# Order of the rounding, the squaring and the turned sums in the residual additions of a two-block network

### What is the reference?

```python
def _rmsnorm(x, g):
    xf = x.astype(jnp.float32)
    y = xf * lax.rsqrt(jnp.mean(xf * xf, axis=-1, keepdims=True) + EPS)
    return (y * g.astype(jnp.float32)).astype(x.dtype)

def _swiglu(x, w_gate, w_up, w_down):
    return (jax.nn.silu(x @ w_gate) * (x @ w_up)) @ w_down

def _layer(x, ...):
    x = x + MACARON * _swiglu(_rmsnorm(x, ffn1_norm), ffn1_w_gate, ffn1_w_up, ffn1_w_down)
    h = _rmsnorm(x, mix_norm)
    ...
    x = x + jnp.concatenate([y_a, y_b, y_c], axis=-1) @ w_out
    x = x + MACARON * _swiglu(_rmsnorm(x, ffn2_norm), ffn2_w_gate, ffn2_w_up, ffn2_w_down)
    return x
```

### What was edited?

In `residual` on ScalarE, the rounding into `gxh` stands ahead of the wait for the sum of squares and of the squaring. `turn_hi` of a pair moves from the next even tile (behind its `gxh`) to the end of the odd tile that closes the pair, and so ahead of the next tile's `ahead`. `turn_hi` of the last pair stays where it was, behind the first work of the next stage. On VectorE, `turn_lo` moves from the end of the even tile to the place between its addition to x and its `gxl`. No instruction is added or taken away.

```diff
@@ scalar_program, residual @@
             act.wait_ge(*S.at("xs", i, m))
+            if i < F_STAGE[5]:
+                act.activation(seq(M.gxh, m), seq(M.x, m), ACT.Copy, scale=gain(m)).then_inc(*S.tick("gxh", i, m))
             act.wait_ge(*S.at("acc", i, m - 1))
             act.activation(M.sq[:, :], seq(M.x, m), ACT.Square).then_inc(*S.tick("sq", i, m))
-            if i < F_STAGE[5]:
-                act.activation(seq(M.gxh, m), seq(M.x, m), ACT.Copy, scale=gain(m)).then_inc(*S.tick("gxh", i, m))
...
             if i + 1 in F_STAGE:
                 f = F_STAGE.index(i + 1)
                 if m % 2 == 0:
-                    if m:
-                        turn_hi(f, m // 2 - 1)
                     take_gain(f, m // 2)
+                elif m < KD - 1:
+                    turn_hi(f, m // 2)
@@ vector_program, residual @@
+            if i + 1 in F_STAGE and m and m % 2 == 0:
+                turn_lo(F_STAGE.index(i + 1), m // 2 - 1)
             dve.wait_ge(*S.at("gxh", i, m))
             dve.scalar_tensor_tensor(seq(M.gxl, m), seq(M.x, m), gain(m), seq(M.gxh, m).bitcast(F32), ALU.mult,
                                      ALU.subtract).then_inc(*S.tick("gx", i, m))
...
-            if i + 1 in F_STAGE:
-                f = F_STAGE.index(i + 1)
-                if m % 2:
-                    turn_parts(f, m // 2)
-                elif m:
-                    turn_lo(f, m // 2 - 1)
+            if i + 1 in F_STAGE and m % 2:
+                turn_parts(F_STAGE.index(i + 1), m // 2)
```

### What did one profiled run look like?

One profiled execution on the slowest core, in us unless ns is written; L12 is line 12 of the kernel. 1 busy time (PEld: TensorE's weight loads), 2 busy tenths in 40 slices (PEclk: granted clock), 3 DMA queues, 4 the chain that ended last, 5 costly groups with the idle time before them and its releaser, 6 DMA issues. The chain is left out here.

```text
span 3150.9 us, 47707 instructions
## 1 busy us (share of the span) xinstructions
PE 3119.1 (99%) x18912; PEld 2783.9 (88%) x18912; DVE 1874.8 (59%) x2519; ACT 1484.3 (47%) x2243; POOL 1589.0 (50%) x814
## 2 busy tenths in 40 slices
PE   9999999999999999999999999999999999999999
PEld 8999888899989998888999877888999788889998
DVE  7545467754665654577564577557645786475553
ACT  6434433543454444335453455545434575454443
POOL 5666533666656655434665533226656112256654
PEclk9999999999999999999999999999999999999999
DMA  4323322332223322322332232322323223323322
GB/s 153 117 94 108 119 78 75 108 118 97 108 94 108 112 104 94 112 81 83 118 108 95 89 94 81 121 92 104 120 94 108 89 95 125 104 94 114 108 103 72
DMA packets 93292, 322.28 MB, mean 102 GB/s; under 512 B 10512, under 2 KB 14992, under 8 KB 93072
## 3 DMA queue, kind: packets, MB, share of 16 engines
q1 hardware_dynamic: 87680, 312.07, 28.7%
q10 hardware_dynamic: 5392, 7.17, 0.7%
HBM read 316.05 MB, written 2.10 MB: 101 GB/s over the span
## 5 line engine op out<-in xcount | busy, mean ns | idle before, releaser
L2943 POOL TENSOR_TENSOR wlo<-raws,whi 128x1024 fp32r<-128x1024 f32 x417 | 1094.5, 2632 | 1084.6 <-ACT whi L1119 1084.3
L1119 ACT ACTIVATE whi<-raws 128x1024 fp32r<-128x1024 f32 x470 | 491.4, 1052 | 409.0 <-PE bank L427 318.1
L423 PE MATMUL bank<-f_hh,whi 128*128 128x512 f32 x904 | 353.5, 391 | 7.9 <-ACT whi L1119 7.9
L424 PE MATMUL bank<-f_hl,whi 128*128 128x512 f32 x904 | 353.2, 391 | 0.0
L2955 POOL TENSOR_TENSOR f_hl<-f_u,f_hh 128x512 fp32r<-128x512 f32 x132 | 177.6, 1345 | 162.3 <-ACT f_hh L1212 162.3
L423 PE MATMUL bank<-gxh,whi 128*128 128x512 f32 x584 | 230.5, 395 | 11.4 <-DVE gxl L2023 11.4
L561 PE MATMUL bank<-gxh,whi 128*128 128x256 f32 x944 | 236.8, 283 | 0.7 <-ACT f_c L1236 0.7
L2940 POOL TENSOR_TENSOR f_sl<-raws,f_sh 128x512 fp32r<-128x512 f32 x118 | 153.5, 1300 | 165.6 <-ACT f_sh L1229 165.4
L561 PE MATMUL bank<-f_th,whi 128*128 128x256 f32 x944 | 236.7, 283 | 0.0
L562 PE MATMUL bank<-f_tl,whi 128*128 128x256 f32 x944 | 236.7, 283 | 0.0
L562 PE MATMUL bank<-f_tl,f_sh 128*128 128x256 f32 x944 | 236.7, 283 | 0.0
(11 more groups left out here) (515 smaller groups left out, 7914.1 us busy)
## 6 DMA issues: line engine op xcount, KB each, us to landing
raws<-stream SPq DMA_DIRECT2D x588, 512.0 KB, 3.3
xa_mem<-memT ACTq DMA_DIRECT2D x2, 1024.0 KB, 6.4
m_dk<-decay ACTq DMA_DIRECT2D x2, 514.0 KB, 4.6
x<-xT ACTq DMA_DIRECT2D x4, 256.0 KB, 5.5
x<-xT SPq DMA_DIRECT2D x4, 256.0 KB, 6.9
outT<-x SPq DMA_DIRECT2D x2, 512.0 KB, 3.0
m_ct<-cos ACTq DMA_DIRECT2D x2, 256.0 KB, 2.7
m_sn<-sin ACTq DMA_DIRECT2D x2, 256.0 KB, 3.4
```

The costliest lines, as they stand in the source:

```text
L423: pe.matmul(out, seq(hi, k, P), h, start=first and k == 0, stop=False)
L424: pe.matmul(out, seq(hi, k, P), l, start=False, stop=False)
L1119: act.activation(M.whi[r][:, :], M.raw[r][:, :], ACT.Copy).then_inc(*S.tick("hi", u))
L2943: pool.tensor_tensor(M.wlo[r][:, :], M.raw[r][:, :], M.whi[r][:, :].bitcast(F32), ALU.subtract).then_inc(*S.tick("lo", u))
```

### How fast was the old version?

| what | us |
|---|---|
| median of 3 runs | 3153.88 |
| profiled execution, its own time | 3152.22 |
| span of the profiled execution | 3150.9 |
| TensorE (PE) busy | 3119.1 (99% of the span) |
| VectorE (DVE) busy | 1874.8 (59%) |
| ScalarE (ACT) busy | 1484.3 (47%) |
| GpSimd (POOL) busy | 1589.0 (50%) |

### Faster or slower?

Run time went up by 1.4%.

The kernel with the change takes 3195.71 us (median of 4 runs, 3195.06 to 3196.29) against 3153.60 us before on the same chip: a ratio of 1.0136, 95% interval 1.0124 to 1.0149. It is slower by 42 us. The profiled execution has a span of 3194.8 us, 43.9 us more than before. TensorE's matmuls are the same in number (18912), but they take 3132.0 us against 3119.1: of the 43.9 us, 31.0 are more idle time of TensorE and 12.9 are the same matmuls taking longer, at a mean granted clock of 0.993 against 0.997.

The account below looks back on a forecast made before the run. The prediction took TensorE, busy 99% of the span, to bound the kernel. Five residuals at 0.3 us (1.5 us) plus 1 us at other stage ends made a 2.5 us gain: 3151.4 us, range 3145 to 3155.

Parts of the forecast that it names:

- TensorE bounds the kernel, and only its idle pieces can be won: Whole kernel: TensorE is busy 99% of the span, so only its idle pieces at the ends of stages can be won.
- VectorE gains about 1 us per pair of tiles and catches up by tile 7: Residuals making turned sums: the shortened chain gains VectorE about 1 us per pair; it catches TensorE by tile 7.
- five waits for the last `gxl`: Ahead of feed-forwards whose residual makes turned sums: TensorE's five waits, 11.4 us in all, were to vanish.
- The rounding of weight unit 4: Same residuals: turn_hi now precedes this rounding, so TensorE newly waits some 1.8 us, about 3 us in two behind retention mixers.
- Later units have slack: Same residuals: weight units after unit 4 were expected to have slack despite the new order; no size given.
- The balance is a gain of 2.5 us: Whole kernel: some 0.3 us won per residual, 1.5 us over five, plus 1 us at other stage ends.
- the 1 us at the other stage ends: Other stage ends, where weight roundings are late too (part of 9.4 us): the shorter step was estimated to win 1 us.
- The way to the slower side: Five residuals: VectorE doesn't catch up, or units 5 and 6 are late too; 2 us each, ending at 3164 us.

### Why was the prediction wrong?

The forecast was 3151.4 us, a gain of some 2.5 us, in a range of 3145 to 3155; a loss of over 0.2% had been given a chance of 0.04. The kernel took 3195.7 us, slower by 1.36%. Time and direction were missed.

**The main cause.** The new order on ScalarE puts the rounding of two weight units 2.5 us apart (6.5 us before), so GpSimd makes their low parts back to back, and these 5.2 us lie over two VectorE instructions that read two tiles each in SBUF: the low part of x times the gain (2.40 us instead of 0.75 us) and the sum of squares (2.88 us instead of 0.68 us), in three of the eight tiles (2, 4 and 6) of each of the five residual additions that make turned sums. Each of these residuals takes 8 us longer. With GpSimd's subtractions cut to a sixteenth of their columns and the rest of the change in place the kernel took 3146.9 us, 48.8 us less; the same cut in the kernel before changed nothing (3152.8 us). The Trainium skill, "SBUF — State Buffer", section "Who interferes with whom", says that a VectorE instruction with two SBUF inputs contends with a GpSimd instruction that reads SBUF, that one with at most one SBUF input, outside the two-port modes, does not, and that issue order decides who blocks. The traces agree: in the kernel after the first subtraction started at 2805.68, 0.57 us ahead of the low part of x (`gxl`), which started at 2806.25 and ended at 2808.65; the sum of squares started at 2808.57, with the second subtraction already begun, and ended at 2811.45, 0.56 us behind the end of that subtraction (2810.89). They agree on the other side of the rule as well: the addition to x, with one input in PSUM, ran in 0.68 us under a subtraction in the kernel before.

**TensorE bounds the kernel, and only its idle pieces can be won.** That held in the main, and it is also why the loss shows: VectorE's longer chain reached TensorE as a wait of 4.35 us at the start of each of the five feed-forwards, where it had been 2.15 to 2.49 us. But idle time was only 31.0 of the 43.9 us between the profiled executions; the other 12.9 us are the same matmuls at a lower granted clock.

**VectorE gains about 1 us per pair of tiles and catches up by tile 7.** This is the step that failed. The prediction shortened VectorE's waits and left its instructions at the durations of before, 0.75 us for `gxl` and 0.68 us for the sum of squares. But those durations hold only for the places where the instructions stood: they became 2.40 and 2.88 us. With the subtractions cut short the step is near its size: a pair of tiles took 8.84 us against 9.57 us before, and all five waits for the last `gxl` vanished. With whole subtractions a pair took 12.67 us. The trace of before had shown the danger: 2.88 us for the same sum of squares behind the last tile, under a double subtraction, and 0.85 us for a `gxl` that touched the end of one.

**The rounding of weight unit 4 (the fifth of the residual's eight) comes 1.8 us late, 3 us behind a retention mixer.** Right: TensorE waited 1.69 or 1.70 us for it in three residuals, and 3.04 and 3.05 us in the two behind a retention mixer.

**Later units have slack.** Wrong in the whole change, since the stretched VectorE chain delays the turned sums and with them the later roundings: unit 6 (the seventh) made TensorE wait 1.50 to 1.55 us in four of these residuals, and the first unit of the next stage 1.46 or 1.47 us in all five (the profile puts it down to "issue"; the rounding begun at 2829.88 took 1.06 us and the matmul started at 2831.04). Right with the subtractions cut short: there neither wait is left.

**The balance is a gain of 2.5 us.** This sum was also added up wrongly: it took 0.3 us in all five residuals, though in two of them the new wait was put at 3 us. By its own terms 3 x 1.8 + 2 x 3 = 11.4 us of new waits stand against 11.4 us of old ones, which leaves nothing but the 1 us at the other stage ends. With the subtractions cut short in both kernels the change is worth 5.9 us (3152.8 to 3146.9 us), and the sum has that sign by luck: in the five residuals 10.1 us of waits went and 11.2 us came, while the other waits for weight roundings fell from 9.4 to 5.7 us and the same matmuls took 2.0 us less.

**The way to the slower side** was named with its parts, VectorE not catching up and later units late, but at 2 us per residual. It was 8 us, because what makes VectorE slower was not among the mechanisms weighed. The clock, worth the 12.9 us named above, was not in the sum either: in the 6 us behind the starts of the five feed-forwards the granted clock was 0.50 to 0.65 in the kernel after, against 1.00, 0.72, 0.76, 1.00 and 1.00 before.

**Which part of the change costs.** With the rounding of x first, alone, the kernel took 3171.7 us; with the turned sums moved, alone, 3212.4 us. Both together, but with the turned sums rounded behind the weight unit, took 3133.6 us, 19.7 us less than the kernel before, with GpSimd's subtractions whole: the two instructions were back at 0.74 and 0.68 us in the even tiles. So neither idea is bad; what decides in the main is which of VectorE's instructions GpSimd's subtractions come to lie over.

### What carries over to other kernels?

Before instructions are reordered on one engine, list for each VectorE instruction with both inputs in SBUF which GpSimd work will lie over it in the new order, and take its duration from a place in the trace where that overlap occurs, not from its mean. A rounding on ScalarE that releases GpSimd is also a start signal for such a hold: two of them 2.5 us apart were too close for subtractions of 2.4 us, which then ran back to back, while 3.1 us, in the kernel before and in the fastest one, left a gap in which the sum of squares could start first. Where a reordering loses, cutting the suspected engine's work to a sliver, in the kernel after and in the kernel before, shows within two runs whether the overlap is the cause. And where a longer wait of TensorE is forecast, its matmuls behind the wait belong in the sum too, at the clock that rows behind such a wait show.

### What did the runs show of the hardware?

Three tenths of a us decide who is held. The sum of squares took 0.68 us when it began 0.22 us ahead of the subtraction (kernel before), and 2.87 us when it began 0.07 us behind it (kernel before with only the rounding of x moved); the subtraction that lost took 2.71 us instead of 2.4 us. The cost is uneven: the shorter instruction loses up to 2.2 us, the longer one 0.3 us.

The granted clock of TensorE stood at 0.52 of full speed, the lower of its two levels (1.2 of 2.4 GHz) for nearly the whole stretch, in the 6 us behind a wait of 4.35 us, before which TensorE had waited three times in the same residual (1.70, 1.50 and 1.46 us). Behind a wait of 2.16 us at the same place it was 1.00. The length of the last wait alone doesn't settle it: in the kernel before a wait of 2.17 us was followed by 0.72, and the longest of these waits, 2.49 us, by 1.00. The lower clock costs on top of the wait that precedes it: 15 matmuls started in those 6 us, against 26.
